# Sample attention: the order of key turns, probabilities, next logits and values product on TensorE

## What was changed

The list of steps is put together in another order. Before, a chunk's part of the list was: three key turns of the next chunk, probabilities of this one, the fourth key turn, values product of this one, one counting round, logits of the next chunk, one counting round. After, it is: four key turns, probabilities, logits of the next chunk, one counting round, values product, one counting round. The same list drives ScalarE and VectorE, so that their copies, maxima and sums change places in the same way. No operation is added or removed.

```diff
             keys = [("k", n + 1, j) for j in range(1 if self.new(n + 1) else 4)] if n < end else []
-            self.steps += keys[:3] + [("p", n)] + keys[3:] + [("o", n)] + [("c", r) for r in itertools.islice(cut, 1)]
+            self.steps += keys + [("p", n)]
             if n < end:
                 self.steps += [("s", n + 1)] + [("c", r) for r in itertools.islice(cut, 1)]
+            self.steps += [("o", n)] + [("c", r) for r in itertools.islice(cut, 1)]
             if self.new(n):
                 self.steps.append(("f", n))
```

## What the kernel has to compute

```python
def diff_core(q, k, v, qpos, kpos, bias_b, lam, lam_init, subln_g):
    logits = jnp.einsum('bqhcd,bkhcd->bhcqk', q, k).astype(jnp.float32) * (B_HEAD_DIM ** -0.5)
    logits = logits + bias.transpose(2, 0, 1)[None, :, None]
    p = jax.nn.softmax(jnp.where(causal, logits, -jnp.inf), axis=-1)
    w = (p[:, :, 0] - lam * p[:, :, 1]).astype(v.dtype)
    o = jnp.einsum('bhqk,bkhe->bqhe', w, v)
...
def dsa_sample(qa, ka, va, qi, ki, wi, cache_k, cache_v, cache_ik, page_table, bias_a):
    idx, valid = select_keys(indexer_scores(qi, wi, ki_all), qpos, n_keys, min(TOPK_MAX, n_keys // 4))
    ...
    return dsa_core(qa, k_sel, v_sel, valid, qpos[None, :, None] - idx, bias_a)
```

## The kernel as it stood

| | before |
|---|---|
| median of 3 executions (lowest to highest) | 2457.06 us (2453.73 to 2460.88) |
| profiled execution: its own time, its span | 2458.09 us, 2456.3 us |
| TensorE (PE) busy, share of the span | 2258.2 us, 92% |
| ScalarE (ACT) busy | 761.6 us, 31% |
| VectorE (DVE) busy | 1102.8 us, 45% |
| turning keys of B, L1898, matmul records | 1024 from 620.4 to 1022.8 us |

### One profiled run, no edit

One profiled execution on the slowest core, in us unless ns is written; L12 is line 12 of the kernel. 1 busy time (PEld: TensorE's weight loads), 2 busy tenths in 40 slices (PEclk: granted clock), 3 DMA queues, 4 the chain that ended last, 5 costly groups with the idle time before them and its releaser, 6 DMA issues. The chain is left out here.

```text
span 2456.3 us, 33616 instructions
## 1 busy us (share of the span) xinstructions
PE 2258.2 (92%) x12185; PEld 1509.6 (61%) x12185; DVE 1102.8 (45%) x2683; ACT 761.6 (31%) x2065; POOL 419.3 (17%) x447
## 2 busy tenths in 40 slices
PE   7999997777888899888898988989999999999999
PEld 4644443444555555555444445478888888888887
DVE  5379998772466543444223123353334333460101
ACT  2552244663555455444210134111111111100000
POOL 1352123112000000144000100032213121102210
PEclk9999997998999999999899999999999999999999
DMA  4211101005899699866400132201111111132221
GB/s 143 77 63 70 49 9 69 1 1 189 325 361 336 232 359 331 286 207 216 176 38 27 59 109 72 87 27 53 36 48 40 35 53 36 35 85 77 68 66 37
DMA packets 184634, 281.83 MB, mean 115 GB/s; under 512 B 17734, under 2 KB 87030, under 8 KB 184470
## 3 DMA queue, kind: packets, MB, share of 16 engines
q1 hardware_dynamic: 154662, 224.75, 26.5%
q0 software_dynamic: 11520, 41.95, 4.8%
q10 hardware_dynamic: 18288, 12.98, 1.8%
HBM read 261.69 MB, written 17.94 MB: 114 GB/s over the span
## 5 line engine op out<-in xcount | busy, mean ns | idle before, releaser
L638 PE MATMUL PS<-region 128*128 128x512 f32 (+5 forms) x864 | 329.4, 536 | 2.3 <-DMA region<-w_in 2.3
L2806 PE MATMUL PS<-region,ffn_w 128*128 128x264 f32 x1408 | 323.3, 388 | 1.6 <-PEq L2256 1.6
L2806 PEld LDWEIGHTS PS<-region,ffn_w 128*128 128x128 f32 x1408 | 269.3, 191 | 48.4 <-issue 1.9
L638 PEld LDWEIGHTS PS<-region 128*128 128x128 f32 (+1 forms) x864 | 153.6, 182 | 162.4 <-issue 142.6
L2806 PE MATMUL PS<-region,side 128*128 128x264 f32 x1056 | 243.3, 387 | 1.6 <-POOL side L2763 1.6
L2026 ACT COPY region<-PS 128x512 f32<-128x512 f32 x352 | 193.3, 593 | 152.3 <-PE PS L1898 72.2
L2806 PEld LDWEIGHTS PS<-region,side 128*128 128x128 f32 x1056 | 198.9, 190 | 35.1 <-POOL side L2763 1.7
L935 DVE TENSOR_SCALAR_CACHE_REDUCE mask<-score,cand 128x384 bf16<-128x384 f32 (+2 forms) x198 | 180.9, 942 | 3.4
L1898 PE MATMUL PS<-ident_f,region 128*128 128x128 f32 x1024 | 141.1, 280 | 24.2 <-ACT region L2026 21.9
L1898 PEld LDWEIGHTS PS<-ident_f,region 128*128 128x128 f32 x1024 | 112.7, 143 | 51.0 <-issue 45.7
L2953 DVE TENSOR_TENSOR ffn_gb<-PS,ffn_u 128x264 f32<-128x264 f32 (+2 forms) x66 | 20.4, 338 | 181.5 <-ACT ffn_u L2917 118.7
(11 more groups left out here) (443 smaller groups left out, 3774.0 us busy)
## 6 DMA issues: line engine op xcount, KB each, us to landing
region<-cache_b_k SPq DMA_DIRECT2D x256, 256.0 KB, 4.7
region<-cache_b_v SPq DMA_DIRECT2D x128, 256.0 KB, 4.9
sa_more_values<-cache_b_v SPq DMA_DIRECT2D x64, 256.0 KB, 4.3
side<-cache_b_v SPq DMA_DIRECT2D x64, 256.0 KB, 5.1
ffn_w<-w_gate SPq DMA_DIRECT2D x11, 1024.0 KB, 5.2
ffn_w<-w_up SPq DMA_DIRECT2D x11, 1024.0 KB, 5.3
region<-w_in SPq DMA_DIRECT2D x4, 2048.0 KB, 7.7
ffn_w<-w_down ACTq DMA_DIRECT2D x7, 704.0 KB, 5.6
```

The source lines that it names most:

```text
L638: last = nc.tensor.matmul(M.PS[0:n, s % 3, 0:chunks[j].width], XT[:, c, t * P:t * P + n], w[j % 2][:, c, 0:chunks[j].width], start=(c == 0 ...
L2806: last = nc.tensor.matmul(M.PS[:, bank, 0:TW], left[:, c, :], right[:, c, :], start=begin and c == 0, stop=(c == KH - 1), skip_group_check ...
```

## A guess before measuring

TensorE was taken as the bound, busy 182.2 of 202 us in later B chunks. Seam 17 us plus folds (5 at most, half likely), less 3 and some rounding, gave about 12 us slower: 2469 us, range 2451 to 2484.

## Timing with the edit

Run time went up by 0.87%.

The changed kernel takes 2480.29 us (median of 8 executions, 2477.39 to 2482.39) against 2459.92 us (8, 2453.73 to 2462.66) for the kernel before: ratio 1.0087, 95% interval 1.0076 to 1.0098, so 20.4 us slower. The profiled execution spans 2479.0 us.

A forecast was written before the change was run, and what follows sets the result against it.

The forecast's parts named there:

- seam: 48 full chunks: fourth key turn waits 0.33 us, logits 0.2 us more; 25 us, 17 after prompt steps hide a third.
- 3 us won: Later B chunks: the new order covers TensorE's waits for the softmax exponentials, winning at most 3.1 us.
- The fold: Folding a finished group loses the 1.9 us of logits that ran before it, three times: 5 us at most, half likely.
- The way to the other side: ScalarE starts chunks with nothing queued; 11.1 us probability-turn and 3.1 us exponential waits vanish, no seam: 2443 us; faster 0.19.

## Looking back

### Why the prediction was right, and where its terms were off

The stage has a part B (attention over all keys) and a part A (over the 256 best keys), each in chunks for two groups of samples. For every chunk TensorE turns the keys, forms logits, turns the probabilities and multiplies them by the values; a fold then finishes a group: VectorE scales the group's sum, and TensorE multiplies it by a constant matrix.

The main cause of the 20.4 us is that TensorE stands idle where a finished group of samples is folded. The order before ran the next chunk's logits between the group's last values product and its fold; the new order runs them ahead of the product, so that TensorE reaches the fold while VectorE has still to add the product and scale the sum. With the folds alone moved behind the next chunk's key turns and probabilities, the changed kernel lost 7.5 us in place of 20.4; with the new order at the folds alone the kernel lost 15.2 us, and 2.3 with those folds moved. Both pairs put the folds at 12.9 us, by the intervals give or take 4 to 5 us. Nearly all of it lies in the A part, with the second and third fold: moving the folds made that part 11.0 and 13.2 us shorter in the two pairs, and the B part 2.4 us shorter and 1.0 us longer, since there the wait only moved on to a prompt step.

That the time came near the forecast is in part luck. The forecast, 12 us slower, put 14 us on a seam, short waits for copies of turned keys in each of the 48 full chunks (17 us, less 3 us won), and 2.5 us on the folds, 16.5 in all, and then took 4.5 us off without a number. The runs have the weights the other way round: 12.9 us for the folds, 5.1 us for the order in the full chunks (2468.10 against 2462.95 us, the two kernels with moved folds), and 2.3 us that the interval does not tell from nothing. One term was far too small and the other far too large.

- Direction and place, right: slower, in this stage alone, and by order only, since TensorE is the bound there. The forecast was 2469 us, 12 us over before; 20 us were measured.
- The fold, "5 us at most, half of it likely": this term failed in size. It counted the 1.9 us of logits that no longer ran there, three times. But the list of steps orders VectorE as well, and what counts is how long VectorE needs to come to the fold's input. TensorE waited 7.9 us at the first fold, where the last of the 33 rounds that count the best scores (five operations over 1056 columns, 6.5 us) stood ahead of the sum, and 3.4 and 3.9 us at the next two, where scalings for the prompt did; 16.9 us at all four, against 1.6 before. The first fold is the longest wait and yet cost little: the kernel before stood 3.7 us at a prompt step behind the same round, and the changed kernel with the folds moved 4.9 us. In the Trainium skill, "TensorE: Matmul & The Clock Gate", Part 1, VectorE's queue is strictly first in, first out; the trace agrees, with the product done at 835.8 us and added at 842.8.
- The slow clock, left out: no instruction was added, but TensorE was busy 11.3 us longer in the stage. The two passes of each of the first three folds took 1.91 to 1.92 us together, behind waits of 7.9, 3.4 and 3.9 us, where those of the kernel before took 1.04 to 1.05 us without a wait. The granted clock was 0.50 from 1060 to 1063 us, at and behind the second fold, and that of the A part fell from 0.93 to 0.90; with the folds moved it was 0.93 again. A wait is thus paid a second time, in the work behind it. The same page of the Trainium skill, Part 1, has the clock at one of two rates, 2.4 GHz or half of that; the 0.50 agrees.
- The seam, too large. The forecast had the fourth key turn wait 0.33 us for one of the two banks that all turned tiles pass through, and the logits 0.2 us for the last copy out of them, with a third of it hidden by prompt steps. In B the key turns paid as forecast (63 waits in place of 45, 28.7 us in place of 21.9), but the logits did not (0.7 us in all, 1.6 before); in A they paid 5.0 us (0.3 before). In all TensorE's waits for the two banks grew from 43.1 to 53.0 us. Too little was set against this: waits for exponentials, for turned probabilities and at the issue of the product fell from 14.3 to 3.4 us, of which only 3 us of waits for exponentials had been counted. With the folds moved, the changed kernel's B part was 11.9 us longer than before (414.6 to 426.5: 6.5 us of idle time and 5.4 us of busy time, at a granted clock of 0.97 in place of 0.98), and its A part 3.1 us shorter (178.8 to 175.7).
- The way to the other side, 2443 us if the waits ahead of the probability turns vanished and no seam appeared: half true. About 16 us of waits did vanish (10.9 as above, 5.0 for banks ahead of the probability turns), but 15 us came back, 11.1 ahead of the key turns and 3.8 ahead of the logits.

That the two halves of the change lean on each other was not foreseen: four key turns first, with the product still ahead of the logits, took 43.0 us more than before, and the logits first, with the old key order, 59.6 us more.

Not settled: with the old order put back at the folds only, under the new order elsewhere, the kernel still lost 16.2 us, 8.7 more than with the folds moved, though TensorE waited as little at the folds. By the profiles about 4.4 us of that is longer busy time in the stage (530.4 against 525.9 us), all of it in the A part (155.8 against 150.7 us, at a granted clock of 0.91 against 0.93); what brings the lower clock there was not isolated.

### What to carry to other kernels

When one list of steps orders several engines, follow a swap on each of them: at the rare steps that wait for a slower engine's result, look at what now stands ahead of that result in the slower engine's queue. Keep other work between every producer and its reader; a reader that lost it cost 13 us (fold behind product) to 43 us (product behind probabilities, with the fourth key turn moved ahead of them) here, and two swaps that each expose one can cover each other. To test a wait, move the waiting step alone, and look where the wait goes: the longest one, 7.9 us, mostly moved on to the next step that needed the slower engine's work. Putting the old order back at the same places changed their other neighbours too, and misled.

### What the runs showed of the hardware that was not expected

The granted clock can fall with no long wait ahead of it. In the changed kernel the waits shortly before 818 us were 0.72 and 1.20 us; the granted clock was 1.00 from 816 to 817 us, 0.64 in the next and 0.50 from 818 to 824 us. The next eight transposes took 1.97 us, where the same line took 1.09 us for eight at 835.8 us:

```profile
814.97 0.44 PE L1960 MATMUL PS<-ident_f,sa_prob 128*128 128x128 f32 x2 [0.72 <-ACT sa_prob L2037]
815.24 0.98 PE L1914 MATMUL PS<-KTBs,QBB 128*128 128x32 f32 x8
816.05 0.39 PE L1948 MATMUL PS<-bias_new,ident_f 128*128 128x32 f32 x2
817.64 0.59 PE L1876 MATMUL PS<-sa_count,const 128*128 128x1 f32 x2 [1.20 <-DVE sa_mask L2081]
818.24 1.97 PE L1431 MATMUL PS<-ident_f,region 128*128 128x128 f32 x8
```

Before that, the engine ran matmuls of 32 columns and of 1 column. In the kernel with the old order put back at the folds alone, the granted clock was 0.67 from 1055 to 1056 us and 0.50 from there to 1062, with no wait over 0.44 us in the ten us before; the changed kernel with the folds moved ran 1050 to 1062 us at 1.00. What brought the clock down in either place was not tested.
